# Half of the expert weight transfers issued by GpSimd instead of SyncE

### Which function is being tuned?

```python
def reference(x, c, w_mod, ...):
    cond = jax.nn.silu(c)
    mod = (cond @ w_mod[l] + b_mod[l]).reshape(b, N_MOD, 1, D_MODEL)
    h = adaln(x, norm1_g[l], mod[:, 0], mod[:, 1])
    x = x + mod[:, 2] * hybrid_mixer(h, w_in[l], w_out[l], ...)
    h = adaln(x, norm2_g[l], mod[:, 3], mod[:, 4])
    x = x + mod[:, 5] * grouped_moe(h, router_w, router_bias, moe_w_gate[l], moe_w_up[l], moe_w_down[l])
    return rmsnorm(x, final_g)

def expert_block(args):          # in grouped_moe, for each expert and its tokens
    xb, e = args
    hid = jax.nn.silu(xb @ w_gate[e]) * (xb @ w_up[e])
    return hid @ w_down[e]
```

### What does the change do?

Who issues a chunk.

Chunks with an even number stay with SyncE. Chunks with an odd number are issued by GpSimd, after its last `w_mod` transfer, under the same conditions on their slots; chunk 1 besides waits for the same `w_out` product as before. The copy `xacc` now stands behind chunk 7. Odd chunks of the main loop are signalled by semaphores of their own. The rare loop for overflowing experts (`over`) stays wholly with SyncE.

```diff
-CHUNKS_BEHIND = {("wo", 1, 1): (0,), ("wo", 2, 0): (1,), ("wo", 2, 1): (2,), ("wo", 3, 0): (3, 4),
-                 ("wo", 3, 1): (5, 6, 7)}
+CHUNKS_BEHIND = {("wo", 1, 1): (0,), ("wo", 2, 1): (2,), ("wo", 3, 0): (4,), ("wo", 3, 1): (6,)}
...
+        odd_full = [ev(f"odd_full{s}") for s in range(ESLOT // 2)]
+
+        def arrival(L, m):
+
+            s = m % ESLOT
+            if L is main:
+                return (odd_full[s // 2], 16 * (m // ESLOT + 1)) if s % 2 else (eslot_full[s], 16 * (TRUNK_FILLS[s] + m // ESLOT + 1))
+            return eslot_full[s], 16 * ((TRUNK_FILLS if s % 2 else MAIN_FILLS)[s] + m // ESLOT + 1)
...
-            for m in range(ESLOT, 12 * NE):
+            for m in range(ESLOT, 12 * NE, 2):
                 sp.wait_ge(main["slot_used"], m - ESLOT + 1)
-                expert_chunk(m, expert_at(m // 12) * EXPERT)
+                expert_chunk(main, m, expert_at(m // 12) * EXPERT)
...
+            def odd_chunk(m):
+
+                dst, src = chunk_source(m, expert_at(m // 12) * EXPERT)
+                nc.gpsimd.dma_start(dst, src).then_inc(arrival(main, m)[0], 16)
+
+            pool.wait_ge(ev("N_scaled"), 4)
+            pool.wait_ge(proj_used, pe_no[("wo", 0, 1)] + 1)
+            odd_chunk(1)
+            pool.wait_ge(*used(ITEMS[last_in(2, NITEMS)]))
+            odd_chunk(3)
+            pool.wait_ge(ev("M_summed3"), 2)
+            odd_chunk(5)
+            pool.wait_ge(*used(ITEMS[last_in(1, NITEMS)]))
+            odd_chunk(7)
             pool.wait_ge(ev("x1_ready"), 4)
             nc.gpsimd.tensor_copy(xacc, x1).then_inc(ev("xacc_ready"), 1)
+            for m in range(ESLOT + 1, 12 * NE, 2):
+                pool.wait_ge(main["slot_used"], m - ESLOT + 1)
+                odd_chunk(m)
...
-                    pe.wait_ge(eslot_full[m % ESLOT], 16 * (fills[m % ESLOT] + expert_fills(m)))
+                    pe.wait_ge(*arrival(L, m))
```

More of the change, by code:

```diff
@@ L292, in transfers, with chunk_source @@
             return sum(2 if n < NFIRST else 1 for n in range(last + 1) if slot_of[n] == slot and ITEMS[n][0] != "mod")
-        def expert_fills(m):
-            return m // ESLOT + 1
+        odd_full = [ev(f"odd_full{s}") for s in range(ESLOT // 2)]
[4 more added lines that the diff above has]
+            return eslot_full[s], 16 * ((TRUNK_FILLS if s % 2 else MAIN_FILLS)[s] + m // ESLOT + 1)
+        def chunk_source(m, start):
+            j = m % 12
+            if j < 8:
+                w, first, width, adj = (moe_w_gate, moe_w_up)[j % 2], (j // 2) * 512 * FF, FF, ADJ
+            else:
+                w, first, width, adj = moe_w_down, (j - 8) * 2 * P * D, D, 1
+            run = adj * width
+            src = bass.AP(w.tensor, start + first, [[run, P], [P * run, SLOT // run], [1, run]])
+            return at(eslot[m % ESLOT], SLOT).rearrange("p (k n) -> p k n", n=run), src
         TRUNK_FILLS = [0 if s is None else transfers(NITEMS - 1, s) for s in (4, 5, None, 2, 3, None, 0, 1)]
@@ L369, in _, with expert_chunk @@
             sp.dma_start(mem[0:32, XG + P:XG + 2 * P], b_mod[:, 0:4096].rearrange("b (k p) -> (b k) p", p=P)).then_inc(ev("params_in"), 16)
[L370 to L382, removed]
+            def expert_chunk(L, m, start):
+                dst, src = chunk_source(m, start)
+                sp.dma_start(dst, src).then_inc(arrival(L, m)[0], 16)
             def first_chunk(m):
-                if m < 2:
+                if m == 0:
                     sp.wait_ge(ev("N_scaled"), 4)
@@ L389, in first_chunk @@
                     sp.wait_ge(ev("M_summed1"), 1)
-                elif m == 5:
-                    sp.wait_ge(ev("M_summed3"), 2)
-                else:
-                    slot = {3: 2, 4: 3, 6: 0, 7: 1}[m]
-                    sp.wait_ge(*used(ITEMS[last_in(slot, NITEMS)]))
-                expert_chunk(m, expert_at(0) * EXPERT)
+                else:
+                    sp.wait_ge(*used(ITEMS[last_in({4: 3, 6: 0}[m], NITEMS)]))
+                expert_chunk(main, m, expert_at(0) * EXPERT)
             for n, it in enumerate(ITEMS[:NITEMS - len(mods)]):
@@ L453, in _ @@
                             sp.wait_ge(over["slot_used"], m - ESLOT + 1)
-                        expert_chunk(m, start)
+                        expert_chunk(over, m, start)
             for n in range(4):
```

### What did one profiled run look like?

The page is one execution under the profiler, slowest core; times in us unless marked ns, Lnnn a source line. Parts: engine busy times, 40 slices in busy tenths (PEclk is TensorE's granted clock), DMA queues, the critical chain, the costliest instruction groups (busy, mean ns, idle before and its releaser), DMA issues.

```text
span 1520.0 us, 15322 instructions
## 1 busy us (share of the span) xinstructions
PE 1412.7 (93%) x6676; PEld 717.0 (47%) x6676; DVE 567.2 (37%) x784; ACT 160.9 (11%) x261; POOL 31.2 (2%) x54
## 2 busy tenths in 40 slices
PE   4989989999999999999989889889999999999995
PEld 3766878888634555335324224224323532532431
DVE  4777488777863034222121122121112212212114
ACT  3000333111100112001001001000000100100102
POOL 2000000000000000000000000000000000000000
PEclk9999999999999999999999999999999999999998
DMA  9999978989799549999999999999999999999993
GB/s 340 370 364 373 359 308 306 377 319 357 290 414 383 205 191 381 422 419 420 420 420 421 420 420 420 421 420 420 421 420 421 402 421 420 420 420 420 420 402 132
DMA packets 120739, 573.66 MB, mean 377 GB/s; under 512 B 6686, under 2 KB 43690, under 8 KB 66730
## 3 DMA queue, kind: packets, MB, share of 16 engines
q1 hardware_dynamic: 113560, 499.28, 81.9%
q0 software_dynamic: 4608, 67.11, 10.9%
q10 hardware_dynamic: 2452, 5.43, 1.0%
HBM read 569.71 MB, written 2.10 MB: 376 GB/s over the span
## 4 chain that ended last, share of the span: by engine, by line
PE 63%; DMA 27%; DVE 7%; issue 1%; ACT 1%; SPq 1%; ACTq 0%; DVEq 0%; POOLq 0%
PE ps L1150 19%; DMA mem<-in_moe_w_up 12%; PE ps L1181 11%; PE ps L837 8%; DMA mem<-in_moe_w_gate 7%; PE ps L1063 6%; DMA mem<-in_w_mod 6%; PE ps L1098 6%; DVE mem L1355 3%; PE ps L1118 2%; PE ps L1159 2%; DMA mem<-in_w_out 2%; DVE mem L1321 1%; DVE mem L1303 1%; PE ps L1185 1%
## 5 line engine op out<-in xcount | busy, mean ns | idle before, releaser
L1150 PE MATMUL ps<-mem 128*64 128x512 f32 x2048 | 455.4, 595 | 32.9 <-DMA mem<-in_moe_w_up 22.8
L1150 PEld LDWEIGHTS ps<-mem 128*64 128x64 f32 x2048 | 141.2, 137 | 334.7 <-issue 334.5
L1303 DVE TENSOR_TENSOR mem<-mem,ps 128x1024 f32<-128x1024 f32 (+1 forms) x100 | 100.9, 1038 | 418.1 <-ACT mem L721 250.9
L1181 PE MATMUL ps<-mem 128*64 128x512 f32 x1024 | 230.2, 597 | 11.3 <-ACT mem L724 6.6
L837 PE MATMUL ps<-mem 128*128 128x256 f32 x864 | 189.6, 380 | 1.1 <-ACT mem L555 1.1
L837 PEld LDWEIGHTS ps<-mem 128*128 128x128 f32 x864 | 163.3, 190 | 24.9 <-ACT mem L555 1.5
L1303 DVE TENSOR_TENSOR mem<-ps,mem 128x512 f32<-128x512 f32 (+4 forms) x103 | 58.1, 603 | 297.5 <-PE ps L1181 129.9
L1321 DVE SCALAR_TENSOR_TENSOR mem<-mem 128x4096 f32<-128x4096 f32 x32 | 143.4, 4482 | 31.8 <-DMA mem<-in_w_mod 31.0
L1181 PEld LDWEIGHTS ps<-mem 128*64 128x64 f32 x1024 | 69.3, 137 | 150.0 <-issue 149.8
L1063 PE MATMUL ps<-mem 128*128 128x512 f32 x256 | 113.4, 601 | 2.9 <-DMA mem<-in_w_out 2.9
L1355 DVE SCALAR_TENSOR_TENSOR mem<-mem 128x512 f32<-128x512 f32 x120 | 90.2, 752 | 4.8 <-DVE mem L1355 0.5
(11 more groups left out here) (262 smaller groups left out, 677.9 us busy)
## 6 DMA issues: line engine op xcount, KB each, us to landing
mem<-in_moe_w_gate SPq DMA_DIRECT2D x64, 2048.0 KB, 28.3
mem<-in_moe_w_up SPq DMA_DIRECT2D x64, 2048.0 KB, 27.3
mem<-in_moe_w_down SPq DMA_DIRECT2D x64, 2048.0 KB, 27.7
mem<-in_w_mod POOLq DMA_DIRECT2D x32, 2048.0 KB, 10.8
mem<-in_w_mod SPq DMA_DIRECT2D x32, 1024.0 KB, 12.6
mem<-in_w_in SPq DMA_DIRECT2D x12, 2048.0 KB, 15.1
mem<-in_w_out SPq DMA_DIRECT2D x8, 2048.0 KB, 11.5
mem<-in_w_in SPq DMA_DIRECT2D x8, 1544.0 KB, 10.3
```

Source lines behind the costliest of these rows:

```text
L1150: ins = mm(bank(own(e) + m)[XH * hf:XH * hf + XH, :], xg[e % 2][:, kt, 0:XH], ws[m][:, kk, hf * 512:(hf + 1) * 512], start=(kt == 0), stop ...
L1181: ins = mm(bank(own(e) + 1 + q)[XH * h:XH * h + XH, :], hidT[:, f, 0:XH], w[:, f % 2, c0:c0 + 512], start=(f == 0), stop=(f == 7))
L1303: return V.tensor_tensor(o, a, b, op)
```

### How long did it take before?

| | |
|---|---|
| median of three runs | 1524.31 us (1521.26 to 1526.64) |
| the profiled execution's own time | 1522.19 us |
| its span | 1520.0 us, granted TensorE clock 0.989 |
| TensorE busy | 1412.7 us (93%) |
| VectorE busy | 567.2 us (37%) |
| GpSimd busy | 31.2 us (2%) |
| bytes moved | 573.66 MB, mean 377 GB/s |
| chain that ended last | PE 63%, DMA 27%, DVE 7% |

### What did the forecast say?

The prediction took the experts to be bound by their weights' bytes at 420 GB/s, which the change leaves alone. It added 2 us for order of arrival and 0 us for the mixer: 1524.3 + 2 = 1526 us, within 1518 to 1544.

### Did it help?

The kernel needs nearly the same time, 0.27% more.

The kernel with the change takes 1528.69 us (median of 20 runs, 1521.16 to 1537.41), the kernel before 1524.16 us (median of 20 runs, 1519.91 to 1527.75). The ratio is 1.0027, with a 95% interval of 1.0014 to 1.0039. The forecast was 1526 us, within 1518 to 1544.

What follows compares the result with a forecast made beforehand.

Steps and rivals of the forecast that it cites:

- The bound: Experts from about 600 us: bound by weight bytes at 420 GB/s, chunks queued well ahead, so who issues hardly matters.
- The 917 us for 184 chunks at 5.0 us: Experts from the first refill at 556.12 us: the remaining chunks take this long, before as after the change.
- The rival of a slower queue: Experts: GpSimd's queue moves bytes at 405 against 420 GB/s, giving 1543 us; slower of any kind had chance 0.38.
- The order of arrival: Experts: even and odd chunks land together every 10 us, even ones up to 5 us later, TensorE up to 3.7 us back; 2 us added.
- the part that would be absorbed: End of experts: last `down` products end some 12 us after the estimated last landing, so part of TensorE's delay is absorbed.
- The mixer: Mixer: chunks 1, 3, 5 and 7 come in parallel with `w_out` while TensorE has work; counted as 0 us.

### Why was the prediction right in its time, and which of its terms were not?

**The main cause.** The kernel became 0.27% slower (1528.69 against 1524.16 us, ratio 1.0014 to 1.0039) because two queues that share the DMA engines deliver part of the next chunk before the needed one is whole. TensorE then runs 3.5 to 4.2 us behind, about one chunk's products, and the kernel never gets that back. Four more kernels show it. The experts' stage, from their first gate and up products to the end of their last `down` products, is 946.0 us before, in one profiled execution of each kernel. It grows by 5.5 us with the change, by 3.7 us with the odd chunks moved only from chunk 8 on, and by 7.1 us with pairs of chunks alternating between the queues. It grows by 0.3 us with all chunks in GpSimd's queue, and by 0.3 us with each chunk halved between both queues. Of the times, 1.0014 to 1.0039 for the change and 1.0020 to 1.0057 for the pairs (1529.35 us) lie apart from 0.9974 to 1.0007 for all chunks in GpSimd's queue (1522.39 us); the halves (1524.00 us) and the odd chunks from chunk 8 on (1526.40 us) are told apart by the traces alone. So neither GpSimd nor a second queue as such costs the time; the order of the bytes does.

**The bound: right for a part of the stage.** The prediction said that the stage is bound by bytes at 420 GB/s, that an issue is queued well ahead, and that who issues hardly matters. The changed kernel moves 420 GB/s at a DMA share of 1.01 from 800 to 1000 us, and its last chunk lands at 1494.6 us where it was 1494.3 us. But bytes are the limit only where TensorE waits for chunks, from about 740 to 1050 us and again just before 1290 us. From about 1050 to 1280 us and after the last wait TensorE waits for no chunk in either kernel and is the limit itself, and what it lags by then decides the end. The 917 us for 184 chunks at 5.0 us are a slip for 920 us, and in the kernel before 938 us pass from the first refill's issue at 556.12 us to the last landing; the slip is the same for both kernels and changes nothing. The page "DMA: Bandwidth & Descriptors" of the Trainium skill (Issuing engines are not separate DMA queues) says that transfers issued by different engines run on the same 16 DMA engines and interleave, and that several issuers save only the time to issue. This trace agrees: 420 GB/s with one queue or two.

**The rival of a slower queue: fell.** It put GpSimd's queue at 405 GB/s, from a mean over the mixer's mixed stretches, and gave 1543 us. With all later chunks in that queue the experts' stretch ran at 420 GB/s and the kernel took 1522.39 us. The mean of a queue over stretches in which it had to share or to wait was no measure of its rate.

**The order of arrival: right in kind, off in form and in size.** The prediction had an even and an odd chunk land together every 10 us, the even one up to 5 us late, and TensorE back by up to 3.7 us. In the trace they are staggered: where TensorE waits for each chunk, their products start 4.4 and 5.6 us apart in turn, against 5.1 and 4.8 us before. Counted from the start of the stage, all of them are late, the odd ones too: 3.5 us at the wait at 745 us, 3.5 to 4.0 us at those up to 1048 us, 4.2 us at the last wait for a chunk. About 3 us of the first figures are bytes of the next chunk that had come ahead of need (1.3 MB, 0.6 of a chunk). The same count gives 5.7 us with pairs of chunks, 0.7 to 1.0 us with halved chunks and nothing above 0.2 us with all chunks in GpSimd's queue, so it goes with the order and not with GpSimd. At the last wait only about 1 us of the 4.2 us is of this kind; the other 3 us are bytes not moved at all, most of them from 1140 to 1230 us, where the rate was 401 instead of 413 GB/s while TensorE was busy all the time. The rate there was 399 and 401 GB/s with odd and paired chunks from chunk 8 on, and 413 and 410 GB/s with all in GpSimd's queue and with halves. That a TensorE which is late frees the slots late, so that the queues run empty for longer, would explain this, but it was not tested. The same page of the Trainium skill (Queues, rings and completion order) has each DMA engine take turns between its queues packet by packet, which is how part of the next chunk comes early. The staggered starts agree with it.

**The step that failed: the part that would be absorbed.** The prediction put 2 us on the order of arrival, taking up to 3.7 us and letting part of it be absorbed, because the last `down` products end some 12 us after its estimate of the last landing, 1487 us. That estimate was wrong: the last chunk of the kernel before landed at 1494.3 us, and its products began at 1494.79 us. More important, a gap between landing and use is no slack for TensorE. Once the products from 1290.82 us (1295.80 us with the change) have begun, TensorE waits no more than 0.8 us at a time in either kernel, so a delay that it has at that point is carried to the end. Of the delay only 0.4 us came back, at the last chunk, for which the kernel before had to wait. In the changed kernel the last chunk lay ready for 6.5 us before TensorE came to it.

**The term that was missing: TensorE's clock.** With uneven arrivals TensorE's waits for up chunks grew from at most 1.9 us to at most 2.7 us. Behind a wait of 2.17 us the 16 products from 1295.80 us took 5.35 us instead of 3.65 us, so they ran in part at the lower of the two clock levels (1.2 instead of 2.4 GHz). The granted clock in their first 3.4 us is 0.53:

```profile
1295.80:1299.20 3.40, 3.40 (x10) 1.00 (x12) 0.00 (x0) 0.00 (x0) 0.00 (x0) 0.53 1.01 419
```

From 749 to 754 us, after a wait of 2.13 us, it has a mean of 0.66. The gate and up products are busy 463.6 us instead of 455.4 us, as much as five such events at 1.7 us. Four of them cost nothing lasting, since TensorE had to wait for the next chunks anyway. The last one came when the waits were over, and its 1.7 us went to the end. The page "Advanced Engine Details and Errata" of the Trainium skill (Clock Domains) says that TensorE's clock is gated to 1.2 GHz when it is idle; the trace agrees with the fall, after idle times of 2.0 to 2.7 us between chunks. Not every such wait brought it: the 16 products behind the second longest, of 2.68 us, took 3.65 us.

```profile
901.48 3.65 PE L1173 MATMUL ps<-mem 128*64 128x512 f32 x16 [2.68 <-DMA mem<-in_moe_w_up]
```

The other executions show the loss of clock as well. The mean of their granted clocks is 0.980 with the change (20 runs), 0.981 with the odd chunks moved only from chunk 8 on and 0.980 with pairs (12 runs each), against 0.9855 before (35 runs), 0.986 with all chunks in GpSimd's queue and 0.986 with halves (12 runs each). No run changed the clock alone, so what it costs is read from one trace. The odd chunks moved only from chunk 8 on had the slower products too (464.2 us busy), but none behind the last wait, of 2.20 us, and their stage is longer by 3.7 instead of 5.5 us. So whether the 1.7 us are lost at the end can differ from execution to execution; how often they are is open.

**The mixer: 0 us, not contradicted.** The experts began 0.8 us later than before in the profiled executions, and kernels with the unchanged mixer began them from 2.7 us earlier to 3.3 us later. What part of the 4.5 us between the medians it has, if any, is open.

The sum for the profiled execution is then: 0.8 us at the start of the experts, 4.2 us of later arrival and 1.7 us of clock make 6.7 us. 0.4 us of it come back at the last chunk, for which the kernel before had to wait, which leaves 6.3 us; the span grew by 6.2 us. The medians differ by 4.5 us, and how these divide is not shown. The predicted 2 us are less than half of that: the direction and the mechanism were right, the absorption that was taken off does not exist, and the clock was left out. That 1526 us came so near to 1528.69 us is in part owed to effects this small, and the range of 1518 to 1544 us was wide against them.

### What carries over to other kernels?

Where transfers fill the DMA engines and are needed in a fixed order, spreading them over queues adds no bandwidth but lets later bytes overtake the needed ones. One queue keeps the order (1522.39 us here, all from GpSimd, ratio 0.9991 with an interval that holds 1), and if two queues must be used, split each transfer over both so that what is needed next is in both (the stage grew by 0.3 us, the ratio is 1.0011 with an interval to 1.0028). To price a delay of arrival, look for the last place at which the consumer waits for the transfers: what it lagged there stayed nearly whole to the end here (6.7 us, of which 6.3 us were left), although the last transfer landed 6.5 us before its use.

### What did the runs show that was not expected?

- A small change of rhythm moved TensorE's clock. Waits for up chunks of at most 1.9 us, in the kernel before and with halved chunks, left the gate and up products at 455.4 and 455.5 us; waits of up to 2.7 us came with 463.6 us. With all chunks in GpSimd's queue and one wait of 2.3 us it was 457.0 us. Over all runs the mean granted clock parts the kernels too: 0.980 to 0.981 with whole chunks alternating between the queues, 0.9855 to 0.986 with the others.
- The DMA engines lost time in a stretch in which TensorE is the limit. With whole chunks alternating between the queues they moved 399 to 401 GB/s from 1140 to 1230 us, where the kernel before moved 413 GB/s, though TensorE was busy all the time in all of them.
- GpSimd's queue by itself delivered what SyncE's does, 420 GB/s in 2 MB transfers, with an issue of 0.7 us each, while GpSimd was otherwise idle.
